# VectorE copies the turned probabilities of the first two row tiles, ScalarE those of the others

## The chip, the cores and the metric

One core of a Trainium2 chip runs the kernel. The metric is the device time of one execution in microseconds (us). A matmul runs on TensorE (PE in the profile), elementwise work on VectorE (DVE) and ScalarE (ACT), indirect transfers are issued by GpSimd (POOL) and most weight loads by SyncE (SP).

## The reference, cut to what matters

Two transformer blocks in a row, 512 tokens of width 1024. The first has a retention half and a sparse-attention half. Of the latter, two branches count here: selected blocks and a window. With 512 tokens all blocks are selected and the window covers everything, so both are causal attention of 8 heads (2 key heads) over 64 columns each, with keys and values of their own:

```
p_slc = masked_softmax(s_slc, smask)
o_slc = jnp.einsum('bgrtks,bgtksd->bgrtd', p_slc, vg)
p_win = masked_softmax(jnp.einsum('bgrtd,bgsd->bgrts', qb, kwb), wmask)
o_win = jnp.einsum('bgrts,bgsd->bgrtd', p_win, vwb)
```

A third branch attends over 31 compressed keys, which a small MLP makes. Everything that follows (output projections, feed-forward, the second block with its 16384 experts) is untouched.

## The kernel before

Each engine has a stream of instructions of its own, in the order in which the program writes them, and waits on semaphores. After the input projection (to about 179 us) comes the attention loop (179 to 308 us), which is written as steps, numbered s, on three engines at once. Its work is cut into 44 **units** (`units`, L588), by branch (22 each), row tile t of 128 tokens, and heads. Row tile 0 has 2 units of 4 heads and 128 keys, row tile 1 has 4 of 2 heads and 256 keys, row tiles 2 and 3 have 8 units of one head with 384 and 512 keys. So units 0 to 5 and 22 to 27 belong to the first two row tiles, and each of these is 512 columns wide.

A unit goes through these stations. Unit u is scored in step u, turned in step u+2, multiplied in step u+3:

- step u, TensorE: scores into PSUM (L2063, the mask at L2065).
- step u, VectorE: the maximum of the scores (L1397), "maximum u" below.
- step u, ScalarE: exponentials and their sums (L967), into one of three SBUF slots.
- step u+2, TensorE: transposes of the probabilities into PSUM bank 3 or 4 (L2131). In row tiles 0 and 1 three matmuls stand ahead of them whose result is not read (`paced`, L2052).
- step u+2: the copy of the turned probabilities from PSUM to SBUF, into one of two slots (`PT`; L959), "copy u" below. Semaphore `at_stored` counts it.
- step u+3, TensorE: the product of the probabilities with the values (L2143), "product u" below. It waits for copy u, and so do the transposes of unit u+2, which use the same bank.

ScalarE's step s is, in this order: copy of unit s-2, exponentials of unit s, now and then a piece for the compressed branch (L972 to L988), and in steps 0 to 3 the high parts of two weight chunks each (`split_high`, L264). VectorE's step s is: maximum of unit s, then the step's other work: group statistics (L1322, L1328), pieces for the compressed branch (L1405 to L1468), in steps 0 to 3 the low parts of weight chunks (`split_low`, L270), and behind the last unit of a row tile the scaling of the output (L1488 to L1497). TensorE's step s is: scores of unit s, in steps 0 to 3 two weight chunks of the compressing MLP (`compress`, which waits for the chunk's low part; step 3 has chunks 6 and 7), pieces for the compressed branch (step 8 transposes at L2074, which wait for VectorE's L1410; steps 30 and 32 transposes of the compressed probabilities at L2109, of which the first wait for VectorE's L1468 and the second for ScalarE's L988), transposes of unit s-2, product of unit s-3.

SP loads a weight chunk into one of four slots when the low part of the chunk three before it is done (L720). The loop ends at the barrier "attention" (L992, L1509, L2147).

Of the kernel before, what the change touches and what calls it, by code (L numbers as in the profile page):

```python
# [149 lines left out]
def build(nc, d):  # L150
# [3 lines left out]
    with ExitStack() as ctx:  # L154
# [13 lines left out]
        def sem(name):  # L168
            if name not in sems:
                sems[name] = ctx.enter_context(nc.semaphore(name))  # L170
            return sems[name]
# [37 lines left out]
        def wait(eng, s, v):  # L209
            if not (isinstance(v, int) and v <= 0):  # L210
                eng.wait_ge(sem(s), v)
# [46 lines left out]
        def split_high(act, c, w=CW):  # L258

            if c[0] >= CHUNKS:  # L260
                return
            act.wait_ge(sem(f"raw_landed{slot(c)}"), landed(c))
            wait(act, "chunk_used", number(c, 1 - RING))
            nc.scalar.activation(WHr[:, slot(c), 0:w], RAW[:, slot(c), 0:w], ACT.Copy).then_inc(sem("high_done"), 1)  # L264
# [318 lines left out]
        PT = W3[:, 1536:2560].rearrange("p (r x) -> p r x", r=2)  # L583
# [4 lines left out]
        units = [(b, t, list(range(h, h + HEADS_OF[t]))) for b in range(2) for t in range(NT) for h in range(0, NH, HEADS_OF[t])]  # L588

        def group_of(u):  # L590
            return NT * units[u][0] + units[u][1]
# [4 lines left out]
        def score_of(s, i):  # L596
            w = (units[s][1] + 1) * P
            return PS[:, s % 3, i * w:(i + 1) * w]

        def turned_of(u):  # L600
            return PS[:, 3 + u % 2, 0:len(units[u][2]) * (units[u][1] + 1) * P]

        def out_bank(u):
            return (5, 7)[group_of(u) % 2]

# [20 lines left out]
        def chunks_at(s):  # L626

            return [2 * s, 2 * s + 1] if s < 4 else []
# [256 lines left out]
        def _(act):  # L885
# [66 lines left out]

            for s in range(len(units) + 2):
                u = s - 2
                if u >= 0:
                    act.wait_ge(sem("at_turned"), u + 1)
                    wait(act, "at_pv", u - 1)
                    src = turned_of(u)
                    nc.scalar.activation(PT[:, u % 2, 0:src.shape[1]], src, ACT.Copy).then_inc(sem("at_stored"), 1)  # L959
                if s < len(units):  # L960
                    b, t, hs = units[s]
                    w = (t + 1) * P
                    act.wait_ge(sem("at_max"), s + 1)
                    wait(act, "at_turned", s - 2)
                    for i, h in enumerate(hs):
                        x = NH * group_of(s) + h
                        last = nc.scalar.activation(EX[:, s % 3, i * w:(i + 1) * w], score_of(s, i), ACT.Exp, bias=nmax[:, x:x + 1],  # L967
                                                    accum_out=zsum[:, x:x + 1])
                    last.then_inc(sem("at_exp"), 1)
                if s == 4:  # L970
                    act.wait_ge(sem("chunk_used"), FIRST["cmp"] + 8)
                    nc.scalar.activation(HU, PS[0:64, 6, :], ACT.Square).then_inc(sem("hidden_act"), 1)  # L972
                if s == 6:
                    act.wait_ge(sem("hidden_dve"), 2)
                    nc.scalar.activation(HT[0:64].rearrange("p w n -> p (w n)"), HU, ACT.Tanh).then_inc(sem("hidden_act"), 1)
                if s == 14:
                    act.wait_ge(sem("hidden_dve"), 1)
                    var = mv.rearrange("p (u s) -> p u s", s=2)[:, :, 1]
                    nc.scalar.activation(var, var, ACT.Sqrt).then_inc(sem("hidden_act"), 1)
                if s == 26:  # L980
                    act.wait_ge(sem("late_shifted"), 1)
                    nc.scalar.activation(E4, E4, ACT.Exp).then_inc(sem("late_exp"), 1)
                    act.wait_ge(sem("late_shifted"), 2)
                    nc.scalar.activation(lbt[:, 4:12], lbt[:, 4:12], ACT.Exp).then_inc(sem("late_exp"), 1)
                if s - 1 in PTC_AT:
                    n = PTC_AT.index(s - 1)
                    act.wait_ge(sem("cmp_pt"), n + 1)
                    nc.scalar.activation(PTC[:, 4 * n:4 * n + 4, :], PS[:, 6, :].rearrange("p (a b) -> p a b", a=4), ACT.Copy)\  # L988
                        .then_inc(sem("cmp_pt_stored"), 1)
                for c in chunks_at(s):  # L990
                    split_high(act, (FIRST["cmp"] + c + LEAD, 0, 0))
# [45 lines left out]
            for m in range(24):  # L1037
# [3 lines left out]
                src = PS[:, m % 4, :]  # L1041
# [191 lines left out]
        def _(dve):  # L1233
# [84 lines left out]
            def group_stats(t):  # L1318
                dve.wait_ge(sem("gn_copied"), t + 1)
                for h in range(RH):  # L1320
                    u = t * 4 + h
                    last = nc.vector.bn_stats(bn6[:, 6 * u:6 * u + 6], Y[:, t, h * P:(h + 1) * P])  # L1322
                if t == NT - 1:
                    link(last)
# [67 lines left out]
            for s in range(len(units) + 3):  # L1392
                if s < len(units):
                    b, t, hs = units[s]
                    x, n, w = NH * group_of(s) + hs[0], len(hs), (t + 1) * P
                    dve.wait_ge(sem("at_scores"), s + 1)
                    nc.vector.tensor_reduce(nmax[:, x:x + n], PS[:, s % 3, 0:n * w].rearrange("p (h k) -> p h k", h=n), AX,  # L1397
                                            ALU.max, negate=True).then_inc(sem("at_max"), 1)
                if s < 4:
                    group_stats(s)  # L1400
                if s == 4:
# [11 lines left out]
                if s == 9:  # L1413
                    dve.wait_ge(sem("mlp_made"), 1)
                    for f in range(2):
                        nc.vector.tensor_scalar(HIDK[:, f, :], PS[:, 6, 64 * f:64 * f + 64], 0.5, None, ALU.mult)
                        for g in range(2):
                            src = PS[:, 6, P + 64 * f + 32 * g:P + 64 * f + 32 * g + 32]
# [60 lines left out]
                u = s - 3  # L1479
                if u >= 0 and ends_group(u):  # L1480
                    b, t, _ = units[u]
                    n = group_of(u)
                    dve.wait_ge(sem("at_pv"), u + 1)
                    if n == 0:
                        dve.wait_ge(sem("gates_mask_ca"), 1)
                        dve.wait_ge(sem("chunk_used"), FIRST["cmp"] + 8)
                    zs = zsum[:, 8 * n:8 * n + 8]
                    link(nc.vector.reciprocal(zs, zs))  # L1488
                    link(nc.vector.tensor_tensor(zs, zs, gates[:, t, 1 + b, :], ALU.mult))
                    ot = OT[:, n % 2, :] if b else Y[:, t, 512:1024]  # L1490
                    nc.vector.tensor_tensor(ot.rearrange("p (h n) -> p h n", h=NH),
                                            PS[:, out_bank(u), :].rearrange("p (h n) -> p h n", h=NH),
                                            zs.unsqueeze(2).to_broadcast([P, NH, DK]), ALU.mult)\
                        .then_inc(sem("at_taken"), 1)
                    if b:
                        dve.wait_ge(sem("at_taken"), n + 1)
                        link(nc.vector.tensor_tensor(Y[:, t, 512:1024], Y[:, t, 512:1024], OT[:, n % 2, :], ALU.add))  # L1497
# [434 lines left out]
        def _(pe):  # L1932
# [122 lines left out]
            for s in range(len(units) + 3):  # L2055
# [78 lines left out]
                if u >= 0:  # L2134
                    b, t, hs = units[u]
                    pe.wait_ge(sem("at_stored"), u + 1)
                    if hs[0] == 0:
                        wait(pe, "at_taken", group_of(u) - 1)
                    for i, h in enumerate(hs):
                        o = (VSL, VWN)[b] + 64 * (h // 4)  # L2140
                        for j in range(t + 1):
                            x = (i * (t + 1) + j) * P
                            last = nc.tensor.matmul(PS[:, out_bank(u), h * DK:(h + 1) * DK], PT[:, u % 2, x:x + P],  # L2143
                                                    PJ[:, j, o:o + DK], start=(j == 0), stop=(j == t))
                    last.then_inc(sem("at_pv"), 1)
# [254 lines left out]
```

## Time and profile before

| | us |
|---|---|
| median of 3 runs | 2421.81 |
| lowest and highest of them | 2419.09, 2422.72 |
| profiled execution, its own time | 2417.92 |
| its span, first to last instruction | 2416.1 |
| TensorE busy (share of the span) | 2329.7 (96%) |
| VectorE busy | 1520.3 (63%) |
| ScalarE busy | 922.2 (38%) |
| mean granted TensorE clock | 0.988 of full |

The shares are those of the whole span; the attention loop is 5% of it, and what its engines wait for is read from the timeline of that stretch. A row of the timeline gives start, duration, engine, line, operation, what it writes and reads, the shape, how many instructions were merged, and in brackets how long the engine had been idle and what released it.

### The profile page before, as it was taken

How to read it: one execution, taken by the hardware profiler on the slowest of the kernel's cores; microseconds unless marked ns; L12 is line 12 of the kernel's file. 1: busy time of each engine (PE TensorE's matmuls, PEld its weight loads, DVE VectorE, ACT ScalarE, POOL GpSimd, SP SyncE). 2: the span in 40 equal slices, each digit the busy share in tenths (PEclk: the TensorE clock that was granted, in tenths of full speed). 3: DMA queues.
4: the chain of work that ended last, by engine and by line, in shares of the span. 5: the costliest groups of instructions: out<-in, count | busy, mean ns of one | idle time of the engine just before them, and what ended most of it. 6: DMA issues, size and time to landing. Idle time of an engine off the chain costs nothing.

```text
span 2416.1 us, 29621 instructions
## 1 busy us (share of the span) xinstructions
PE 2329.7 (96%) x11220; PEld 1951.3 (81%) x11220; DVE 1520.3 (63%) x2588; ACT 922.2 (38%) x1337; POOL 841.6 (35%) x620
## 2 busy tenths in 40 slices
PE   7989888999999999899999999999999999999996
PEld 6879877888887888678888888888888888888884
DVE  4366547777535667467877774552222788888888
ACT  4346534333325435443333333443223333333332
POOL 0030011121000000000048777886760766666651
PEclk9999999999999999999999999999999999999998
DMA  6211045887322221133356666559676999999993
GB/s 217 77 56 62 1 151 164 278 276 236 106 96 79 87 76 64 61 131 101 114 153 145 147 145 134 122 120 275 144 190 224 327 363 357 349 351 364 365 350 130
DMA packets 205116, 434.21 MB, mean 180 GB/s; under 512 B 54113, under 2 KB 104305, under 8 KB 204465
## 3 DMA queue, kind: packets, MB, share of 16 engines
q1 hardware_dynamic: 81840, 251.79, 30.6%
q0 software_dynamic: 72368, 119.73, 18.5%
q10 hardware_dynamic: 50768, 60.82, 7.4%
q8 instruction: 89, 1.46, 0.2%
q14 instruction: 51, 0.41, 0.1%
HBM read 369.22 MB, written 63.05 MB: 179 GB/s over the span
## 4 chain that ended last, share of the span: by engine, by line
PE 92%; DVE 4%; ACT 2%; issue 1%; DMA 1%; POOL 0%; DVEq 0%; SPq 0%; ACTq 0%
PE PS L275 28%; PE PS L276 27%; PE PS L277 27%; PE PS L2200 1%; PE PS L2300 1%; PE PS L2143 1%; PE PS L2063 1%; PE PS L2131 1%; PE PS L2278 1%; ACT A L455 1%; PE PS L1988 0%; DMA RAW<-in_w_in 0%; DVE PS L1861 0%; PE PS L419 0%; DMA RAW<-in_peer_v 0%
## 5 line engine op out<-in xcount | busy, mean ns | idle before, releaser
L270 DVE TENSOR_TENSOR WL<-RAW,WH 128x1024 fp32r<-128x1024 f32 (+1 forms) x414 | 506.0, 1223 | 607.7 <-ACT WH L264 576.9
L275 PE MATMUL PS<-HH,WH 128*128 128x512 f32 x1696 | 669.4, 395 | 8.7 <-DVE HL L436 7.0
L276 PE MATMUL PS<-HL,WH 128*128 128x512 f32 x1696 | 661.5, 390 | 0.0
L277 PE MATMUL PS<-HH,WL 128*128 128x512 f32 x1696 | 661.4, 390 | 0.0
L848 POOL DMA_INDIRECT gates<-A,PLACE x256 | 434.3, 1696 | 332.6 <-DVE PLACE L1792 206.4
L264 ACT ACTIVATE WH<-RAW 128x1024 fp32r<-128x1024 f32 (+1 forms) x414 | 435.1, 1052 | 271.3 <-PE PS L277 235.8
L275 PEld LDWEIGHTS PS<-HH,WH 128*128 128x128 f32 x1696 | 319.4, 188 | 80.6 <-DVE HL L436 10.0
L277 PEld LDWEIGHTS PS<-HH,WL 128*128 128x128 f32 x1696 | 319.2, 188 | 67.2
L276 PEld LDWEIGHTS PS<-HL,WH 128*128 128x128 f32 x1696 | 319.6, 188 | 64.7 <-issue 1.0
L275 PE MATMUL PS<-WH,WGH 128*128 128x512 f32 x768 | 299.1, 389 | 4.6 <-DVE WGL L1845 4.0
L276 PE MATMUL PS<-WL,WGH 128*128 128x512 f32 x768 | 298.8, 389 | 0.0
L277 PE MATMUL PS<-WH,WGL 128*128 128x512 f32 x768 | 298.8, 389 | 0.0
L855 POOL DMA_INDIRECT A<-in_peer_v,V_AT x128 | 176.3, 1377 | 145.9 <-DVE PS L1861 124.0
L275 PEld LDWEIGHTS PS<-WH,WGH 128*128 128x128 f32 x768 | 144.1, 188 | 36.0 <-issue 5.1
L863 POOL DMA_INDIRECT A<-acts,A_AT x128 | 152.9, 1195 | 47.7 <-issue 38.4
L277 PEld LDWEIGHTS PS<-WH,WGL 128*128 128x128 f32 x768 | 144.1, 188 | 30.0
L276 PEld LDWEIGHTS PS<-WL,WGH 128*128 128x128 f32 x768 | 144.2, 188 | 29.9
L1177 ACT ACTIVATE WGH<-A 128x384 fp32r<-128x384 f32 x128 | 67.2, 525 | 254.8 <-DVE A L1842 223.3
L1861 DVE SCALAR_TENSOR_TENSOR PS<-A,PS 128x1024 f32<-128x1024 f32 x127 | 162.9, 1283 | 1.2
L819 POOL DMA_DIRECT2D A<-in_w_ada x48 | 34.0, 710 | 357.0 <-DVE A L1363 190.7
L275 PE MATMUL PS<-WH,HH 128*128 128x512 f32 (+1 forms) x352 | 137.9, 392 | 11.9 <-DVE A L1678 5.5
L276 PE MATMUL PS<-WL,HH 128*128 128x512 f32 (+1 forms) x352 | 136.5, 388 | 0.0
(348 smaller groups left out, 2759.4 us busy)
## 6 DMA issues: line engine op xcount, KB each, us to landing
RAW<-in_peer_u SPq DMA_DIRECT2D x128, 512.0 KB
RAW<-in_peer_v SPq DMA_DIRECT2D x128, 512.0 KB
A<-in_w_ada POOLq DMA_DIRECT2D x48, 512.0 KB, 4.6
A<-gates ACTq DMA_DIRECT2D x32, 768.0 KB
A<-acts ACTq DMA_DIRECT2D x32, 768.0 KB
RAW<-in_ffn_up SPq DMA_DIRECT2D x44, 512.0 KB
gates<-A POOLq DMA_DIRECT2D x16, 1024.0 KB, 6.6
acts<-GATE SPq DMA_DIRECT2D x64, 256.0 KB
```

Source lines behind the costliest of these rows:

```text
L264: nc.scalar.activation(WHr[:, slot(c), 0:w], RAW[:, slot(c), 0:w], ACT.Copy).then_inc(sem("high_done"), 1)
L270: nc.vector.tensor_tensor(WLr[:, slot(c), 0:w], RAW[:, slot(c), 0:w], WH[:, slot(c), 0:w], ALU.subtract).then_inc(sem("low_done"), 1)
L275: nc.tensor.matmul(out, L[0], R[0], start=first, stop=False)
L276: nc.tensor.matmul(out, L[0], R[1], start=False, stop=False)
L277: return nc.tensor.matmul(out, L[1], R[0], start=False, stop=last)
L455: nc.scalar.activation(TMP[:, k % 2, :], PS[:, k, :], ACT.Identity, bias=bias(k), scale=sc)\
L819: pool.dma_start(ADA[:, m % ADAS, :].rearrange("p (k n) -> p k n", k=2), ada[m // 4, m % 4])\
L848: pool.indirect_dma_start(out=gate_list, out_offset=bass.IndirectOffsetOnAxis(ap=PLACE[:, t, u:u + 1], axis=0), in_=SHARES[:, t, u:u + 1], ...
L855: pool.indirect_dma_start(out=ROWS[:, u % SLOTS, :], out_offset=None, in_=dr["peer_v"], in_offset=bass.IndirectOffsetOnAxis(ap=V_AT[:, u:u ...
L863: pool.indirect_dma_start(out=AG[:, u:u + 1], out_offset=None, in_=act_list, in_offset=bass.IndirectOffsetOnAxis(ap=A_AT[:, u:u + 1], axis ...
L1177: nc.scalar.activation(WGHr[:, v % 4, :], WF[:, v % 2, :], ACT.Copy).then_inc(sem("w_high"), 1)
L1861: ins = nc.vector.scalar_tensor_tensor(ACC, row, PW[:, u:u + 1], ACC, ALU.mult, ALU.add)
```

## The change

The copy of unit u moves from ScalarE to VectorE where the unit belongs to row tile 0 or 1: 12 of 44 copies, each 128x512. On VectorE it stands in step u+2 right behind the maximum, ahead of the step's other work, and so waits there for TensorE's transposes of that step. It waits for the same semaphores as before. Where a unit's predecessor is copied by the other engine, both engines wait for the predecessor's copy, so that `at_stored` counts in order. TensorE's and SP's streams are the same.

```
--- before.py
+++ after.py
@@ -599,6 +599,9 @@
 
         def turned_of(u):
             return PS[:, 3 + u % 2, 0:len(units[u][2]) * (units[u][1] + 1) * P]
+
+        def kept_by_dve(u):
+            return u >= 0 and units[u][1] < 2
 
         def out_bank(u):
             return (5, 7)[group_of(u) % 2]
@@ -952,9 +955,11 @@
 
             for s in range(len(units) + 2):
                 u = s - 2
-                if u >= 0:
+                if u >= 0 and not kept_by_dve(u):
                     act.wait_ge(sem("at_turned"), u + 1)
                     wait(act, "at_pv", u - 1)
+                    if kept_by_dve(u - 1):
+                        act.wait_ge(sem("at_stored"), u)
                     src = turned_of(u)
                     nc.scalar.activation(PT[:, u % 2, 0:src.shape[1]], src, ACT.Copy).then_inc(sem("at_stored"), 1)
                 if s < len(units):
@@ -1396,6 +1401,14 @@
                     dve.wait_ge(sem("at_scores"), s + 1)
                     nc.vector.tensor_reduce(nmax[:, x:x + n], PS[:, s % 3, 0:n * w].rearrange("p (h k) -> p h k", h=n), AX,
                                             ALU.max, negate=True).then_inc(sem("at_max"), 1)
+                u = s - 2
+                if 0 <= u < len(units) and kept_by_dve(u):
+                    dve.wait_ge(sem("at_turned"), u + 1)
+                    wait(dve, "at_pv", u - 1)
+                    if not kept_by_dve(u - 1):
+                        wait(dve, "at_stored", u)
+                    src = turned_of(u)
+                    nc.vector.tensor_copy(PT[:, u % 2, 0:src.shape[1]], src).then_inc(sem("at_stored"), 1)
                 if s < 4:
                     group_stats(s)
                 if s == 4:
```

In the rows below and behind, the changed kernel's lines are 3 to 13 higher than those of before (L1402 is L1397, L1411 is the new copy, L1333 is L1328, L1418 to L1423 are L1405 to L1410, L1501 is L1488, L1475 and L1477 are L1462 and L1464).

VectorE, the maximum of step 4 to those of steps 6 and 7, before (A, PS and MISC are the big SBUF region, PSUM and the small SBUF region):

```order
L1397 TENSOR_REDUCE MISC<-PS 128x2
L1328 BN_AGGR MISC<-MISC 128x2 x16
L1331 TENSOR_SCALAR MISC<-MISC 128x16
L1488 RECIPROCAL MISC<-MISC 128x8
L1489 TENSOR_TENSOR MISC<-MISC 128x8
L1491 TENSOR_TENSOR A<-PS,MISC 128x512
L1397 TENSOR_REDUCE MISC<-PS 128x2
L1405 TENSOR_SCALAR HH_scratch<-HH_scratch 64x512
L1406 TENSOR_TENSOR HH_scratch<-PS,HH_scratch 64x512
L1397 TENSOR_REDUCE MISC<-PS 128x1 x2
```

And in the changed kernel:

```order
L1402 TENSOR_REDUCE MISC<-PS 128x2
L1411 COPY A<-PS 128x512
L1333 BN_AGGR MISC<-MISC 128x2 x16
L1336 TENSOR_SCALAR MISC<-MISC 128x16
L1501 RECIPROCAL MISC<-MISC 128x8
L1502 TENSOR_TENSOR MISC<-MISC 128x8
L1504 TENSOR_TENSOR A<-PS,MISC 128x512
L1402 TENSOR_REDUCE MISC<-PS 128x2
L1411 COPY A<-PS 128x512
L1418 TENSOR_SCALAR HH_scratch<-HH_scratch 64x512
L1419 TENSOR_TENSOR HH_scratch<-PS,HH_scratch 64x512
L1402 TENSOR_REDUCE MISC<-PS 128x1
```

One copy stands behind each maximum, ahead of the variance (L1333), of the hidden layer's two instructions (L1418, L1419) and, in step 7, of L1423.

VectorE, from the maximum of step 26 to the one of step 29, before:

```order
L1397 TENSOR_REDUCE MISC<-PS 128x2
L1488 RECIPROCAL MISC<-MISC 128x8
L1489 TENSOR_TENSOR MISC<-MISC 128x8
L1491 TENSOR_TENSOR A<-PS,MISC 128x512
L1497 TENSOR_TENSOR A<-A 128x512
L1397 TENSOR_REDUCE MISC<-PS 128x2
L1462 TENSOR_TENSOR HH_scratch<-HH_scratch,CON 128x256 x4
L1464 TENSOR_REDUCE MISC<-HH_scratch 128x32
L1397 TENSOR_REDUCE MISC<-PS 128x1
L1466 TENSOR_SCALAR MISC<-MISC 128x32
L1467 RECIPROCAL MISC<-MISC 128x32
L1468 TENSOR_TENSOR HH_scratch<-HH_scratch,MISC 128x1024
```

And in the changed kernel:

```order
L1402 TENSOR_REDUCE MISC<-PS 128x2
L1411 COPY A<-PS 128x512
L1501 RECIPROCAL MISC<-MISC 128x8
L1502 TENSOR_TENSOR MISC<-MISC 128x8
L1504 TENSOR_TENSOR A<-PS,MISC 128x512
L1510 TENSOR_TENSOR A<-A 128x512
L1402 TENSOR_REDUCE MISC<-PS 128x2
L1411 COPY A<-PS 128x512
L1475 TENSOR_TENSOR HH_scratch<-HH_scratch,CON 128x256 x4
L1477 TENSOR_REDUCE MISC<-HH_scratch 128x32
L1402 TENSOR_REDUCE MISC<-PS 128x1
L1411 COPY A<-PS 128x512
```

The copies stand ahead of the output's scaling (L1501 to L1510), of the masked exponentials and their sum (L1475, L1477) and of the compressed probabilities' factors (L1479).

## Rows read from the trace of the kernel before

**Rows 1.** The page: chain of waits that ended last, by engine.

```profile
PE 92%; DVE 4%; ACT 2%; issue 1%; DMA 1%; POOL 0%; DVEq 0%; SPq 0%; ACTq 0%
```

**Rows 2.** By line: the copies of turned probabilities, and VectorE's copies from PSUM; ns min/median/max.

```profile
L959 ACT ACTIVATE A<-PS x44: 472/596/600, 195.5 to 305.9; 128x512 f32<-128x512 f32 x28, 128x384 f32<-128x384 f32 x16
...
L1659 DVE COPY A<-PS x4: 278/278/291, 961.4 to 962.0; 128x128 f32<-128x128 f32 x4
```

**Rows 3.** Timeline of VectorE, steps 2 to 7; start us, us, engine, line.

```profile
193.38 0.86 DVE L1322 BATCH_NORM_STATS2 MISC<-A 128x6 f32<-128x128 f32 x4
...
197.95 1.22 DVE L270 TENSOR_TENSOR WL<-RAW,WH 128x1024 fp32r<-128x1024 f32 x1 [2.58 <-ACT WH L264]
...
199.09 0.68 DVE L1397 TENSOR_REDUCE MISC<-PS 128x2 f32<-128x512 f32 x1
...
205.30 0.68 DVE L1397 TENSOR_REDUCE MISC<-PS 128x2 f32<-128x512 f32 x1
...
208.25 0.68 DVE L1397 TENSOR_REDUCE MISC<-PS 128x2 f32<-128x512 f32 x1
...
209.90 1.00 DVE L1397 TENSOR_REDUCE MISC<-PS 128x1 f32<-128x384 f32 x2
...
211.70 0.68 DVE L1410 SCALAR_TENSOR_TENSOR HH_scratch<-HH_scratch,PS 64x512 f32<-64x512 f32 x1 [0.79 <-ACT HH_scratch L975]
```

**Rows 4.** Timeline of ScalarE, copies 0 and 1.

```profile
195.46 0.60 ACT L959 ACTIVATE A<-PS 128x512 f32<-128x512 f32 x1 [2.91 <-PE PS L2131]
...
201.67 0.60 ACT L959 ACTIVATE A<-PS 128x512 f32<-128x512 f32 x1 [2.81 <-PE PS L2131]
```

**Rows 5.** Timeline of TensorE, steps 3 to 8.

```profile
199.23 0.33 PE L275 MATMUL PS<-WH,BLH 128*64 128x256 f32 x1 [1.74 <-DVE WL L270]
...
206.24 1.00 PE L2143 MATMUL PS<-A 128*128 128x64 f32 x8
...
208.39 1.00 PE L2143 MATMUL PS<-A 128*128 128x64 f32 x8
...
212.43 0.46 PE L2074 MATMUL PS<-CON,HH_scratch 64*128 64x64 f32 x4 [0.34 <-DVE HH_scratch L1410]
```

**Rows 6.** Timeline of VectorE, steps 24 to 30.

```profile
253.32 0.74 DVE L1445 TENSOR_TENSOR HH_scratch<-PS,CON 128x256 f32<-128x256 f32 x2
...
254.40 0.20 DVE L1488 RECIPROCAL MISC<-MISC 128x8 f32<-128x8 f32 x1 [0.33 <-PE PS L2143]
...
260.24 0.68 DVE L1397 TENSOR_REDUCE MISC<-PS 128x2 f32<-128x512 f32 x1
...
262.72 0.69 DVE L1397 TENSOR_REDUCE MISC<-PS 128x2 f32<-128x512 f32 x1
...
266.03 0.56 DVE L1397 TENSOR_REDUCE MISC<-PS 128x1 f32<-128x384 f32 x1
...
268.25 0.55 DVE L1397 TENSOR_REDUCE MISC<-PS 128x1 f32<-128x384 f32 x1
...
270.24 0.20 DVE L1488 RECIPROCAL MISC<-MISC 128x8 f32<-128x8 f32 x1 [0.18 <-PE PS L2143]
```

**Rows 7.** Timeline of ScalarE, copy 22.

```profile
253.55 0.60 ACT L959 ACTIVATE A<-PS 128x512 f32<-128x512 f32 x1 [0.39 <-PE PS L2131]
```

**Rows 8.** Timeline of TensorE, steps 27 to 32.

```profile
260.52 1.00 PE L2143 MATMUL PS<-A 128*128 128x64 f32 x8
...
263.56 1.10 PE L2143 MATMUL PS<-A 128*128 128x64 f32 x8 [0.71 <-ACT A L959]
...
265.81 1.00 PE L2143 MATMUL PS<-A 128*128 128x64 f32 x8
...
268.38 0.66 PE L2109 MATMUL PS<-CON,HH_scratch 128*128 128x128 f32 x4 [1.09 <-DVE HH_scratch L1468]
...
274.02 0.63 PE L2109 MATMUL PS<-CON,HH_scratch 128*128 128x128 f32 x4 [1.94 <-ACT HH_scratch L988]
```

**Rows 9.** Windows: 9 us around the slow stretch, busy us of each engine, granted clock.

```profile
274.00:283.00 9.00, 8.98 (x45) 8.53 (x46) 1.12 (x2) 3.58 (x10) 0.00 (x0) 0.62 0.00 0
```

More of the change, by code:

```diff
@@ L601, in turned_of, with kept_by_dve @@
             return PS[:, 3 + u % 2, 0:len(units[u][2]) * (units[u][1] + 1) * P]
+        def kept_by_dve(u):
+            return u >= 0 and units[u][1] < 2
         def out_bank(u):
@@ L954, in _ @@
                 u = s - 2
-                if u >= 0:
+                if u >= 0 and not kept_by_dve(u):
                     act.wait_ge(sem("at_turned"), u + 1)
                     wait(act, "at_pv", u - 1)
+                    if kept_by_dve(u - 1):
+                        act.wait_ge(sem("at_stored"), u)
                     src = turned_of(u)
@@ L1398, in _ @@
                                             ALU.max, negate=True).then_inc(sem("at_max"), 1)
+                u = s - 2
+                if 0 <= u < len(units) and kept_by_dve(u):
+                    dve.wait_ge(sem("at_turned"), u + 1)
+                    wait(dve, "at_pv", u - 1)
+                    if not kept_by_dve(u - 1):
+                        wait(dve, "at_stored", u)
+                    src = turned_of(u)
+                    nc.vector.tensor_copy(PT[:, u % 2, 0:src.shape[1]], src).then_inc(sem("at_stored"), 1)
                 if s < 4:
```

## Prediction

> **What bounds the kernel now.** I read the chain of waits first: TensorE carries 92% of the chain that ended last and VectorE 4% [rows 1]. So time moves only where a TensorE instruction starts later or earlier. Next I asked for the lines of the changed copy: 44 copies at L959, 195.5 to 305.9 us, median 596 ns, of which 12 (units 0 to 5 and 22 to 27) change engine [rows 2]. A TensorE product waited for such a copy once, 0.71 us [rows 8]. Removing ScalarE work is then worth little by itself, and the question is what 12 more copies do to VectorE's in-order stream. For that I read the timeline of each engine in two stretches, steps 2 to 8 (191 to 213 us) and steps 24 to 31 (252 to 271 us). Everything before is untouched, and everything behind starts at the barrier that ends the attention loop, so a lag at its last step moves the rest of the kernel along.
>
> **Price of one copy.** VectorE has no 128x512 copy from PSUM here, but it has a 128x128 one of 278 ns [rows 2]. Its reductions of PSUM take 0.68 us for 512 columns and 0.55 us for 384 [rows 3, 6], some 0.13 us for 128 columns; the small copy and three such steps make 0.68. A following instruction starts about 0.08 us before the recorded end of the one before it (197.95 and 1.22 are followed by 199.09, [rows 3]). So a copy lasts 0.68 us and pushes what is behind it on VectorE by 0.60. Bounds: the ScalarE copy's 0.60 us below, and 0.69 (the longest 512-column reduction of this kind) above; I take 0.68, which both rows give. The Trainium skill (VectorE: DVE Perf Modes, the perf-mode tier table) lists a copy with a PSUM operand at up to twice the rate, while its paragraph on PSUM operands gives fp32 one times; the small copy's 278 ns speaks for the second, and by the first the sum below would be near +2.1 us.
>
> **Units 0 to 5.** TensorE's product of unit u stands one step behind its transposes, about 2.2 us later, so a copy has that much time if its engine is free. ScalarE was. Numbers below are VectorE's times as they would become.
> - Copy 0 starts when its transposes are done, at 195.46, as ScalarE's did [rows 4]. The statistics of step 2, done at 193.38 in the profile, now follow it (196.06, 0.78 to the next), then the two subtractions that make the low parts of compress chunks 6 and 7 (1.14 each): 196.84 and 197.98. TensorE was already waiting 1.74 us for chunk 7 until 199.23 [rows 5]. Now it waits for chunk 6 to 196.84+1.22+0.06 = 198.12, and two chunks at 1.44 us each end at 201.00, where they ended at 200.67: **lag 0.33**. ScalarE makes chunk 7's high part earlier (it stood behind copy 0 and the exponentials that follow it), which buys nothing, since VectorE's in-order low part is now what is late.
> - Copy 1 starts 0.33 behind ScalarE's 201.67 [rows 4], at 202.00. Statistics and two low parts behind it (0.60+0.78+1.14+1.14) put the maximum of step 4 at 205.66; it was at 205.30 [rows 3].
> - Copy 2 follows at 206.26 and ends 206.94. The product of unit 2 stood at 206.24 [rows 5], with the lag at 206.57; it starts 206.98: **lag 0.74**.
> - From one maximum to the next, 205.30 to 208.25 [rows 3], VectorE did 0.60 of maximum and 2.35 of variance and output scaling. So copy 2 leaves at 206.86, the maximum of step 5 is at 209.21, copy 3 runs 209.81 to 210.49. The product of unit 3 stood at 208.39 [rows 5], with the lag at 209.13; it starts 210.53: **lag 2.14**. This is the largest hand-over of the first part.
> - The rest of step 5 (208.25 to 209.90 less 0.60 is 1.05, [rows 3]) and maximum 6 (0.47), copy 4 from 211.93, maximum 7, copy 5 from 213.00, and L1410 from 213.60 to 214.28: its end releases the transposes of the compressed MLP, at 212.43 before [rows 5], at 214.33 now: **lag 1.90**, since that wait of 0.34 gives a little back. From unit 6 on the copies are ScalarE's again and the lag is carried: **+1.9 us**.
>
> **Units 22 to 27.** Times in the profile's frame. VectorE is full here: its two idle times between 252.7 and 270.2 are 0.33 and 0.18 us [rows 6].
> - Copy 22 waits for its transposes to 253.56, where ScalarE's began [rows 7]. It puts the next instruction, L1445, from 253.32 to 254.16; of those 0.84 the 0.40 are free because L1488 had to wait until 254.40 anyway [rows 6]. Behind: +0.44. Copy 23: +1.04 on everything from maximum 26 (260.24, now 261.28).
> - Copy 24 runs 261.88 to 262.56. The product of unit 24 stood at 260.52 [rows 8]: it starts 262.61, **lag 2.09**. Copy 25 (maximum 27 from 262.72 to 264.36) ends 265.64; product 25 from 263.56 to 265.69, lag 2.13; its wait of 0.71 for ScalarE is replaced, not removed.
> - Copy 26 stands behind the masked exponentials and their sum (maximum 28 from 266.03 to 268.27, then 0.48) and ends 269.43; product 26 from 265.81 to 269.48: **lag 3.67**, the worst.
> - The transposes of the compressed probabilities wait for L1468 on VectorE, which has by then five copies ahead of it: 0.44+4x0.60 = 2.84, so 268.38 becomes 271.22 and TensorE gives back 0.83. Copy 27 adds 0.60, 3.44 by then; L1488 stood at 270.24 with 0.18 of idle ahead of it [rows 6] and loses that idle and the overlap of 0.08, so it goes to 273.42. The chain then runs over maximum 31, its exponentials and the stored transposes, all behind L1488: **+3.2 us** at step 32, carried to the end.
>
> **Other edits.** The waits for the copies of the other engine at the borders (units 6, 22 and 28) cost nothing: those copies are over 1.7 us or more before, except copy 27, which ends 272.23 while ScalarE has exponentials until about 272.3. ScalarE loses 12x0.6 us of work that stood off the path. SP's load of the third w_out chunk waits for chunk 6's low part and goes out some 2.7 us later; ScalarE rounds it near 202, with 3.5 us behind it before its next exponentials can start, so I cost it at nothing; uncovered it would add at most the 2.7 us.
>
> **Sum.** 1.9+3.2 = +5.1 us on the profiled execution's 2417.92 us (span 2416.1 and 1.8 around it), which lies 3.9 us under the median of the runs, 2421.81. The forecast of the median is **2426.9 us**. With copies of 0.60 us it would be +4.3, with 0.69 +5.2.
>
> **The rivals.**
> - *A longer slow stretch.* TensorE's clock was at 0.62 of full over 274 to 283 us [rows 9], which is its 1.2 GHz level for 6.8 us, behind an idle time of 1.94 us of TensorE [rows 8]; it cost up to 9x0.38 = 3.4 us. The change adds idle times of 2.1, 0.9 and 1.6 us within nine microseconds ahead of it. One more such stretch gives +8.5, 2430.3 us. Against: the idle 1.74 us of [rows 5] brought none. 17%.
> - *The slow stretch lost.* The same work may fall so that the present stretch does not come: +5.1-3.4 = +1.7, 2423.5 us. 12%. The Trainium skill (TensorE: Matmul & The Clock Gate, its first part) calls the phase of the gate free of the kernel's start; by that either could differ from run to run. No single profile shows that.
> - *Not slower.* ScalarE's relief reaches TensorE while VectorE's copies stay hidden. The price is the two waits of TensorE that ScalarE stood behind, 1.74 and 0.71 us [rows 5, 8]: -2.4, 2419.4 us. It decides at steps 2 and 5: it needs VectorE to have chunk 6 and copy 3 ready when TensorE comes. VectorE's idle 2.58 us before 197.95 [rows 3] speaks for it, its order, with the copy ahead of the low parts, against. 8%.
> - *Copies at twice the rate.* Fixed 0.14 us plus half of 0.54 gives 0.41 us and 0.33 to the next; the same two walks end at +0.6 and +1.5, 2423.9 us. Against: the small copy [rows 2]. 5%.
>
> **How the numbers follow.** A measurement tells about 0.2% from no change, 4.8 us. The forecast gets 55%, and lies so near that bound that only 0.35 of it counts as slower; with the longer stretch's 0.17 that is 0.52. Within are its other 0.20, the lost stretch 0.12, the fast copy 0.05 and 0.06 of the relief: 0.43. Faster are 0.02 of the relief, together with a lost stretch, and 0.03 that I do not see: 0.05. The range, 2421.5 to 2432.0, reaches from just under no change to the added slow stretch with 1.7 us of spread, and leaves the relief out.
>
> **What would show it.** In the changed profile: a 128x512 copy of 0.68 us on VectorE x12; a wait of TensorE for chunk 6 in place of the one for 7; products of units 3, 24 and 26 waiting for a VectorE copy by 1.4, 2.1 and 1.5 us; no wait of that kind for units 0, 1, 5, 22 and 23; the attention loop's last product some 5 us later. If those products start unwaited, or the loop's end has moved by under 2 us at an unchanged clock, the prediction is wrong.

## The result and the profile after

| | us |
|---|---|
| before, median of 20 runs | 2417.70 |
| changed, median of 20 runs | 2423.61 |
| ratio, with its 95% interval | 1.0024 (1.0015 to 1.0033) |
| profiled execution of the changed kernel, its own time | 2421.36 |
| its span | 2419.6 |

One of the 20 runs of the changed kernel took 4684 us and is left out of the ratio. By the ratio the change costs 0.24% of 2417.7, or 5.8 us (3.6 to 8.0); +5.1 was forecast. The other single runs lie between 2417.91 and 2428.65 us, far wider than the effect, so one execution alone could not have shown it.

On TensorE the product L2143 of before is L2156 in the changed kernel, the transposes of the compressed probabilities L2109 are L2122, those of the MLP L2074 are L2087. The page first: engine times, then the chain of waits, as [rows 1].

```profile
PE 2331.0 (96%) x11220; PEld 1952.9 (81%) x11220; DVE 1528.1 (63%) x2600; ACT 915.5 (38%) x1325; POOL 842.0 (35%) x620
...
PE 91%; DVE 4%; ACT 2%; issue 1%; DMA 1%; POOL 0%; DVEq 0%; SPq 0%; ACTq 0%
```

VectorE is 7.8 us busier, ScalarE 6.7 us less busy, and TensorE carries the chain as before. At this resolution there is nothing to see; the change is one of order. The new copy by itself (ns least, median, most), who waited for it, and then all waits of TensorE between 180 and 325 us (us in total, times, longest):

```profile
L1411 DVE COPY A<-PS x12: 673/681/692, 195.4 to 275.0; 128x512 f32<-128x512 f32 x12
...
  PE PS L2156: 3.4, 3
```

```profile
PE PS L2156 <- DVE A L1411: 3.4, 3, 1.9
...
PE PS L275 <- DVE WL L270: 2.0, 1, 2.0
PE PS L2122 <- ACT HH_scratch L993: 1.9, 1, 1.9
```

The copy costs 0.68 us, as priced. Three products of twelve waited for one by the list (products 2, 3 and 24). Where one product had waited for a ScalarE copy by 0.71 us [rows 8], three now wait for VectorE copies by 3.4 us.

Steps 2 to 5 on VectorE, beside [rows 3]:

```profile
195.40 0.69 DVE L1411 COPY A<-PS 128x512 f32<-128x512 f32 x1 [2.00 <-PE PS L2144]
196.01 0.86 DVE L1327 BATCH_NORM_STATS2 MISC<-A 128x6 f32<-128x128 f32 x4
196.79 2.34 DVE L270 TENSOR_TENSOR WL<-RAW,WH 128x1024 fp32r<-128x1024 f32 x2
...
210.78 0.68 DVE L1402 TENSOR_REDUCE MISC<-PS 128x2 f32<-128x512 f32 x1
211.38 0.68 DVE L1411 COPY A<-PS 128x512 f32<-128x512 f32 x1
211.98 0.41 DVE L1418 TENSOR_SCALAR HH_scratch<-HH_scratch 64x512 f32<-64x512 f32 x1
```

The first row is what the diff could not say: VectorE stands idle for 2.00 us at the head of its stream, waiting for transposes, while the statistics and both low parts, which need nothing from them, stand behind the copy. Each copy then takes exactly 0.60 us of the stream (210.78, 211.38, 211.98).

TensorE in the same steps, beside [rows 5]:

```profile
198.05 0.33 PE L275 MATMUL PS<-WH,BLH 128*64 128x256 f32 x1 [2.04 <-DVE WL L270]
...
199.50 0.40 PE L275 MATMUL PS<-WH,BLH 128*64 128x256 f32 x1
...
201.83 0.41 PE L277 MATMUL PS<-WH,BLL 128*64 128x256 f32 x1
...
208.56 1.10 PE L2156 MATMUL PS<-A 128*128 128x64 f32 x8 [0.39 <-DVE A L1411]
...
212.12 1.10 PE L2156 MATMUL PS<-A 128*128 128x64 f32 x8 [1.15 <-DVE A L1411]
...
215.90 0.46 PE L2087 MATMUL PS<-CON,HH_scratch 64*128 64x64 f32 x4
```

The wait of 1.74 us for chunk 7 has become one of 2.04 us for chunk 6 (198.05; forecast 198.12). From 199.5 on the same matmuls come every 0.21 us where they had come every 0.12: TensorE runs at 1.2 GHz, its lower level, until 202.9. That was not forecast at this place. The two product waits for copies 2 and 3 are there, and step 8's transposes stand at 215.90. Its steps lie 0.06 us earlier than those of before (scores of step 2 at 190.94 and 191.00), so the lag is 3.53 us, not 1.90.

VectorE and TensorE in the second stretch, beside [rows 6 to 8]:

```profile
261.62 1.00 PE L2156 MATMUL PS<-A 128*128 128x64 f32 x8
...
266.07 1.10 PE L2156 MATMUL PS<-A 128*128 128x64 f32 x8 [1.90 <-DVE A L1411]
...
269.16 1.97 PE L2156 MATMUL PS<-A 128*128 128x64 f32 x8
...
273.37 1.59 PE L2156 MATMUL PS<-A 128*128 128x64 f32 x8
...
275.26 0.60 PE L2122 MATMUL PS<-CON,HH_scratch 128*128 128x128 f32 x4
...
280.86 0.63 PE L2122 MATMUL PS<-CON,HH_scratch 128*128 128x128 f32 x4 [1.95 <-ACT HH_scratch L993]
```

```profile
265.34 0.68 DVE L1411 COPY A<-PS 128x512 f32<-128x512 f32 x1
...
268.42 0.68 DVE L1411 COPY A<-PS 128x512 f32<-128x512 f32 x1
...
272.20 0.68 DVE L1411 COPY A<-PS 128x512 f32<-128x512 f32 x1
...
277.07 0.20 DVE L1501 RECIPROCAL MISC<-MISC 128x8 f32<-128x8 f32 x1
```

These steps begin 3.48 us later than before (scores of step 24 at 255.27, before 251.79). With that taken off, copies 24, 25 and 26 start at 261.86, 264.94 and 268.72, where 261.88, 264.96 (265.64 less 0.68) and 268.75 (269.43 less 0.68) were forecast. VectorE has lost the idle time ahead of the reciprocal, as forecast. Product 24 waits 1.90 us. Products 25 and 26 show no wait: TensorE is at 1.2 GHz again from 267.7 to 274.5 (products of 1.97 and 1.59 us where 1.00 to 1.10 is usual). Product 25 still starts where it was forecast (269.16, forecast 265.69 plus 3.48), 0.06 us behind the end of its copy; product 26 starts 0.49 us behind the end of its copy, so there TensorE itself is late. The second L2122 lies at 277.38 with the 3.48 off, against 274.02 before: +3.36, forecast +3.2.

Two 30 us windows show the clock (the busy time of each engine, then the granted clock, DMA share and GB/s), for the changed kernel; before, these windows have 1.00 and 0.89:

```profile
190.00:220.00 30.00, 25.92 (x203) 24.82 (x201) 22.13 (x59) 14.77 (x38) 0.00 (x0) 0.94 0.33 106
260.00:290.00 30.00, 25.57 (x169) 24.36 (x168) 21.39 (x46) 12.62 (x37) 0.00 (x0) 0.83 0.00 1
```

So two readings were left to part by experiment. **Theory:** 5.1 us come from VectorE's order, and the clock adds or takes a microsecond or two around it. **Rival:** the clock does it, through the idle times, and the order alone would cost little.

### The profile page after: what moved, and what is told of

It is laid out like the page before. It is cut to its first block, busy times and chain, and to the rows that moved or that the text cites. A ratio compares the mean times of both kernels' runs of the same rounds, so it can differ in the third digit from the quotient of the medians.

```text
span 2419.6 us, 29621 instructions
## 1 busy us (share of the span) xinstructions
PE 2331.0 (96%) x11220; PEld 1952.9 (81%) x11220; DVE 1528.1 (63%) x2600; ACT 915.5 (38%) x1325; POOL 842.0 (35%) x620
## 3 DMA queue, kind: packets, MB, share of 16 engines
q1 hardware_dynamic: 81840, 251.79, 30.6%
## 4 chain that ended last, share of the span: by engine, by line
PE 91%; DVE 4%; ACT 2%; issue 1%; DMA 1%; POOL 0%; DVEq 0%; SPq 0%; ACTq 0%
PE PS L275 28%; PE PS L277 27%; PE PS L276 27%; PE PS L2213 1%; PE PS L2313 1%; PE PS L2156 1%; PE PS L2076 1%; PE PS L2291 1%; PE PS L2144 1%; DMA RAW<-in_w_in 1%; ACT A L455 1%; PE PS L2001 0%; DVE PS L1874 0%; DVE WL L270 0%; PE PS L419 0%
```

## The experiments

A lag below is read from the two profiles, against the kernel before, from the scores of step 2 (first stretch, ends with step 8's transposes) or of step 24 (second stretch). The loop's end is the end of its last product, counted from the scores of step 2. A gain or loss of time in us is worked out from the ratio; the plain difference of the two medians lies up to some 1 us beside it (for the first half below 3.6 in place of 2.7), which is no more than the interval allows.

### Each half alone

The table of the copies on VectorE is cut to units 0 to 5, and to 22 to 27.

```
         def kept_by_dve(u):
-            return u >= 0 and units[u][1] < 2
+            return 0 <= u < 6
```
```
         def kept_by_dve(u):
-            return u >= 0 and units[u][1] < 2
+            return 22 <= u < 28
```

> Only units 0 to 5 are copied by VectorE. My theory (TensorE waits for copies 2 and 3 behind VectorE's in-order work, and for the low part of chunk 6): TensorE's transposes at step 8 come 1.9 us later than before at an unchanged clock, nothing is lost in the second half, median +1.9 us. If the change's loss came from the clock alone, products 2 and 3 would start without a wait of their own and the lag would be under 0.5 us wherever no slow stretch falls into steps 3 to 8.

> Only units 22 to 27 are copied by VectorE. My theory: nothing before step 24; the first transposes of the compressed probabilities 2.8 us later than before (counted from the scores of step 24), the second ones 3.2 us later, median +3.2 us. If only the products' own waits counted and not VectorE's full stream, the lag would be given back by step 32, where TensorE waits 1.9 us anyway, and the median would be within 1 us of before.

Measured: the first half 2420.56 us against 2417.00, ratio 1.0011 (1.0002 to 1.0021), +2.7 us; the second 2419.94, ratio 1.0015 (1.0006 to 1.0025), +3.6 us. Together 6.3, for both at once 5.8. The first half's lag at step 8 is 3.52 us and nothing is added in the second; the second half's lag is 0.00 at step 8, 3.37 at step 30 and 3.32 at step 32. The lags of the changed kernel are 3.53, 3.40 and 3.36. The halves are independent, and both cost.

### The copy twice

Ahead of each VectorE copy stands the same copy once more, into a piece of a weight buffer that is free there.

```
                     src = turned_of(u)
+                    link(nc.vector.tensor_copy(W3[:, 3584:4096], src))
                     nc.vector.tensor_copy(PT[:, u % 2, 0:src.shape[1]], src).then_inc(sem("at_stored"), 1)
```

> The change with every VectorE copy made twice (the first one into unused space, and waited for, so 0.7 us more each). My theory, the same walk with 1.3 us instead of 0.6 per copy: about +6 us at step 8, about +7.4 us more at step 32, median +13 us against before, some +7.5 against the change. If VectorE had slack for the copies, or the loss were the clock's, the second copies would cost less than half of that.

Measured: 2434.34 us, ratio 1.0070 (1.0057 to 1.0083), +17 us. The waits of TensorE for copies rise from 3.4 us in 3 places to 8.9 in 6, and the wait for chunk 6 to 2.8:

```profile
PE PS L2157 <- DVE A L1412: 8.9, 6, 3.5
...
PE PS L275 <- DVE WL L270: 2.8, 1, 2.8
```

12 extra copies of 0.69 us (0.72 with the wait between the two) are 8.6 us of VectorE, 4.3 in each half; above the change it is some 11 us (17 less 5.8), where 7.5 were expected. The lags show where they lie. Step 8 lags 8.22 us (about 6 expected), 4.7 more than in the change; step 32 lags 7.52 (7.4 expected), 4.2 more than in the change. Between the two stretches another 2.05 us is lost, with TensorE's clock at 0.79 of full over 220 to 240 us, where it is 1.00 in the change. So VectorE's time behind a copy is TensorE's time in these steps, about one for one, and most of the expectation's miss lies in the first stretch, where it had left out the change's own slow clock, and in the slow clock behind it.

### The same copies, another place

Units 0 to 5 on VectorE, as in the first half above, but in steps 2 and 3 the copy stands behind the step's statistics and low parts.

```
+                if s >= 4:
+                    copy_turned(s - 2)
                 if s < 4:
                     group_stats(s)
...
                         split_low(dve, (FIRST["cmp"] + c + LEAD - 1, 0, 0))
+                if s < 4:
+                    copy_turned(s - 2)
```

> Units 0 to 5 on VectorE as in the first of these kernels, but in steps 2 and 3 the copy stands behind the step's two low parts instead of ahead of them. ScalarE then makes the high part of chunk 7 early and VectorE can use it. My theory (place in the in-order stream, not the engine, sets the loss): TensorE's wait of 1.7 us for chunk 7 goes, step 8 comes 1.7 to 1.9 us EARLIER than before, median -1.8 us. If 0.68 us copies on VectorE cost by themselves, it would be slower than before by up to 2 us like the first kernel.

Measured: 2414.71 us, ratio 0.9989 (0.9980 to 0.9998), 2.7 us **faster** than before (0.5 to 4.8); the lag at step 8 is -2.05 us. TensorE waits for no chunk any more (it waited 1.74 before and 2.04 in the change). VectorE in steps 2 and 3:

```profile
194.70 0.86 DVE L1327 BATCH_NORM_STATS2 MISC<-A 128x6 f32<-128x128 f32 x4
195.48 2.57 DVE L270 TENSOR_TENSOR WL<-RAW,WH 128x1024 fp32r<-128x1024 f32 x2
197.96 0.68 DVE L1404 COPY A<-PS 128x512 f32<-128x512 f32 x1
```

The same instruction in the same number, on the same engine, with two of the six moved: +2.7 us at the head of the step, -2.7 behind its other work. Some 1.6 us of that difference is the clock's, which falls in step 3 only with the first order; at full clock the lags at step 8 are 1.95 (two experiments below) and -2.05 us. The engine was hardly what cost, in this half; the place was. The gain was possible since ScalarE, without its copies, makes the high parts earlier, which is the relief that the prediction had as a rival.

### The same place on ScalarE

If the place is what counts, the kernel before must gain from it too: no copy changes engine, but in steps 2 and 3 ScalarE's copy stands behind the exponentials and the high parts.

```
+                if s >= 4:
+                    act_copy(s - 2)
                 if s < len(units):
...
                     split_high(act, (FIRST["cmp"] + c + LEAD, 0, 0))
+                if 2 <= s < 4:
+                    act_copy(s - 2)
```

> The kernel before (all copies on ScalarE), with ScalarE's copy in steps 2 and 3 behind its exponentials and its two high parts instead of ahead of them. This is the relief of ScalarE alone, with nothing added to VectorE. Expected: the wait of 1.7 us for chunk 7 goes, -1.8 us at step 8 and in the median. If the rival that ScalarE was never on the path holds, the time is that of before.

Measured: 2415.37 us, ratio 0.9992 (0.9983 to 1.0001), which does not quite exclude no change; the lag at step 8 is -2.42 us in the profile, and the wait for a chunk is gone. So the 1.74 us of [rows 5] were ScalarE's order: chunk 7's high part stood behind a copy that waited for TensorE. Between -2.42 here and -2.05 with the copies on VectorE lie 0.37 us, both at full clock: so much the engine itself costs once the place is good.

### The clock held up: the change

What is the order's share, and what the clock's? TensorE's idle times are filled with matmuls that nothing reads (the program does so elsewhere already), so many that they end about when the wait would: 14 ahead of chunk 6, 9, 15, 6 and 12 ahead of products 3, 24, 25 and 26, and 15 ahead of step 32's transposes.

```
+            PACED_AT = {3: 9, 24: 15, 25: 6, 26: 12}
...
                 for c in chunks_at(s):
+                    if c == 6:
+                        paced(4, 14)
...
+                if s == PTC_AT[1]:
+                    paced(3, 15)
...
                 u = s - 3
+                if u in PACED_AT:
+                    paced((s + 1) % 3, PACED_AT[u])
```

> The change, with matmuls whose result is not read laid into TensorE's known idle times: 14 ahead of chunk 6, 9 ahead of product 3, 15, 6 and 12 ahead of products 24, 25 and 26, and 15 ahead of the transposes of step 32 (0.107 us each, all shorter than the idle time they fill). Theory of the hand-overs plus clock: the products start at the same times from VectorE's copies, the granted clock stays at its upper level from 190 to 310 us, and the slow stretches' cost there goes: about 3 to 5 us less than the change, near or below the kernel before. If the slow stretches had nothing to do with idle time, the time stays that of the change.

The clock is now full in both windows:

```profile
190.00:220.00 30.00, 28.30 (x237) 27.11 (x235) 23.07 (x61) 14.93 (x39) 0.00 (x0) 1.00 0.32 111
260.00:290.00 30.00, 28.45 (x220) 26.51 (x218) 21.36 (x44) 12.64 (x36) 0.00 (x0) 1.00 0.00 1
```

and TensorE's timeline is the prediction's, without its disturbance (L2163 are the products, L2090 step 8's transposes, L2127 those of the compressed probabilities):

```profile
198.18 0.33 PE L275 MATMUL PS<-WH,BLH 128*64 128x256 f32 x1 [0.31 <-DVE WL L270]
...
207.12 1.10 PE L2163 MATMUL PS<-A 128*128 128x64 f32 x8 [0.39 <-DVE A L1411]
...
210.67 1.10 PE L2163 MATMUL PS<-A 128*128 128x64 f32 x8
...
214.45 0.46 PE L2090 MATMUL PS<-CON,HH_scratch 64*128 64x64 f32 x4
...
273.23 0.66 PE L2127 MATMUL PS<-CON,HH_scratch 128*128 128x128 f32 x4 [0.17 <-DVE HH_scratch L1481]
```

The lag at step 8 is 1.95 us (forecast 1.90), at step 30 2.82 (2.84), at step 32 3.18 (3.2). The time however is 2421.50 us, ratio to before 1.0019 (1.0008 to 1.0029): +4.6 us, only some 1 to 2 us under the change, where 3 to 5 were expected. That part of the expectation missed. In the profiles the loop ends 3.27 us earlier than in the change; the part on why the prediction was right says where that went.

### The clock held up: the kernel before

The twin: 13 such matmuls ahead of chunk 7, 15 ahead of step 32's transposes.

```
                 for c in chunks_at(s):
+                    if c == 7:
+                        paced(4, 13)
                     compress(c)
...
+                if s == PTC_AT[1]:
+                    paced(3, 15)
```

> The kernel before, with 13 matmuls whose result is not read ahead of chunk 7 and 15 ahead of the transposes of step 32, in TensorE's idle times. Expected if idle times bring the slow stretches: no slow stretch from 190 to 310 us, some 3 us less than before. Otherwise the time of before.

Measured: 2415.38 us, ratio 0.9997 (0.9988 to 1.0006), no difference that can be told, where some 3 us less were expected, though its loop ends 2.49 us earlier in the profile and the clock is full in both windows. With the kernel above it gives the cleanest figure for the change: at full clock on both sides the loops end 2.64 + 2.49 = 5.13 us apart. The forecast sum was 5.1.

### Both edits on the kernel before

ScalarE's copy behind the other work in steps 2 and 3, and 15 matmuls ahead of step 32's transposes. The edits are those above.

> Both edits on the kernel before: ScalarE's copy behind the high parts in steps 2 and 3, and the 15 matmuls ahead of the transposes of step 32. Expected -1.8 from the first and -3 from the second: some 5 us less than before.

Measured: 2414.90 us, ratio 0.9987 (0.9976 to 0.9997): 3.1 us faster than before and, by the two ratios, 0.37% faster than the change, so it beats both kernels. Some 5 us less were expected, so the clock's part missed here as above. It is not told apart from the kernel with VectorE's copies behind the low parts (0.9989).

### ScalarE's 0.71 us at product 25

The wait of [rows 8] that the change was to take over from ScalarE. In the kernel before, two exponentials of the compressed branch (L982 and L984) are moved from step 26, ahead of copy 25, to step 27, behind it.

```
+                if s == 27:
+                    act.wait_ge(sem("late_shifted"), 1)
+                    nc.scalar.activation(E4, E4, ACT.Exp).then_inc(sem("late_exp"), 1)
...
-                if s == 26:
-                    act.wait_ge(sem("late_shifted"), 1)
-                    nc.scalar.activation(E4, E4, ACT.Exp).then_inc(sem("late_exp"), 1)
...
```

> The kernel before, with ScalarE's two late exponentials (L982, L984) moved from step 26 to step 27, behind copy 25. This takes away the 0.7 us for which product 25 waits for ScalarE, and adds nothing to VectorE. My theory (in steps 25 to 30 VectorE's stream is what is late): product 25 starts some 0.7 us earlier, but the transposes at step 30 wait for VectorE that much longer, and the lag there against before is 0 to +0.2 us; no change in the median. If ScalarE's relief were worth its wait, the transposes of step 30 would come 0.7 us earlier.

Measured: 2417.93 us against 2416.72, ratio 1.0005 (0.9997 to 1.0014), no gain. Product 25 does not wait any more, and the transposes of step 30, L2109, wait 1.94 us where they waited 1.09:

```profile
269.67 1.11 PE L2109 MATMUL PS<-CON,HH_scratch 128*128 128x128 f32 x4 [1.94 <-DVE HH_scratch L1468]
```

The 0.71 us of [rows 8] were slack handed from one wait to the next: VectorE's stream ended the chain here already before the change. Relief of ScalarE had nothing to give in this stretch. (The slow stretch behind it came at another time here, and its clock over 260 to 290 us is 0.89 as before.)

### Both kernels once more

> The changed kernel, profiled once more. Lags at an unchanged clock as before (1.9 and 3.2 us); the slow stretches of TensorE's clock may fall in other places, and step 8 and step 32 then lie elsewhere by up to 1.7 us.

> The kernel before, profiled once more, for the same reason: the same start times between its instructions wherever the clock is at its upper level, the slow stretches possibly elsewhere.

One execution each, profiled. The change: 2422.52 us, lags 3.51, 3.25 and 3.20, clock 0.94 and 0.83 in the two windows, as in its first profile. Before: 2416.78 us, lags of 0.01, but the slow stretch behind step 32 cost less and the loop ended 1.65 us earlier than in the first profile:

```profile
190.00:220.00 30.00, 27.06 (x230) 26.21 (x229) 20.76 (x60) 18.63 (x48) 0.00 (x0) 1.00 0.34 110
260.00:290.00 30.00, 25.03 (x181) 23.46 (x180) 19.82 (x42) 15.95 (x44) 0.00 (x0) 0.94 0.00 1
```

The order repeats to 0.01 us where the clock is full, and the end of the loop moves by 1.7 us with the clock.

## Why the prediction was right

- **Price of the copy.** 0.68 us and a push of 0.60, both as taken, the first from a 128x128 copy and reductions and not from the ScalarE copy. Twice the rate, a rival at 5%, fell with it. The Trainium skill (VectorE: DVE Perf Modes, the perf-mode tier table) has up to twice the rate for a copy with a PSUM operand; this fp32 copy does not come near that bound, and the trace agrees with the page's paragraph on PSUM operands, which gives fp32 one times.
- **Units 0 to 5, +1.9.** Chunk 6 forecast at 198.12; 198.11 found twice (198.05 in the change, 198.18 at full clock, each set to the scores of step 2); lag 1.95 at full clock. The mechanism, a copy that waits at the head of an in-order stream with unrelated work behind it, is shown by moving the copies of steps 2 and 3 alone: the lag of 3.52 became -2.05 us. In the changed kernel itself the term is 3.53: a slow stretch of 3.4 us behind the idle 2.04 adds 1.6. The prediction had the longer idle times in steps 27 to 29 as the danger (17%) and named the 1.74 us of [rows 5] as evidence against; it did not foresee that 2.04 at this place would do it.
- **Product waits.** Forecast 0.41, 1.4, 2.1, 0.75 and 1.5 us for products 2, 3, 24, 25 and 26; found 0.39, 1.15, 1.90, none and none. Copies 24 to 26 start within 0.03 us of the forecast. The waits of products 3 and 24 are as forecast by their start times: product 3 lags product 2 by another 1.41 us, product 24 lies 2.07 later against its step (before 260.52 less 251.79, now 266.07 less 255.27; 2.09 forecast). The listed idle time is shorter, since it is counted from the recorded end of the matmul before, which the next one overlaps. Product 26 alone came late by the slow clock (4.08 us later, 3.67 forecast). With the idle times filled and the clock full, products 24, 25 and 26 start at 264.62, 267.71 and 271.49; with the 2.03 us off by which that kernel's step 24 lies later, these are 262.59, 265.68 and 269.46, forecast 262.61, 265.69 and 269.48.
- **Units 22 to 27, +3.2.** 2.82 at step 30 and 3.18 at step 32 at full clock (forecast 2.84 and 3.2), 3.40 and 3.36 in the change. From there the loop's end lag falls to 2.38: before, the slow stretch of [rows 9] lasts 6.8 us; now one comes at 267.7 and another of 3.4 us at 281.4, so part of what had been paid behind step 32 is paid before it, beside waits.
- **A longer slow stretch, 17%.** It came, if all of the loop is counted: TensorE is at 1.2 GHz for 3.4, 6.8 and 3.4 us of the changed loop, for 6.8 us of the one before. It did not cost the 3.4 us at which the prediction priced it: the loops end 5.92 us apart in the first two profiles, and 5.13 with the clock full on both sides, so the clock's net part in the loop is 0.8 us. By the second two profiles, whose loops end 7.5 us apart, it is 2.4 us.
- **Not slower, 8%.** Half of its mechanism exists: the 1.74 us of [rows 5] are worth 2.0 to 2.4 us at step 8, but only with the copy behind the other work, and the 0.71 us of [rows 8] are worth nothing. The prediction had named that order as what speaks against it.
- **Other edits.** SP's later load was costed at nothing, and the runs bear it out: counted from the loop's end, the output projection's first transposes and first matmuls (3.3 and 12.3 us behind it) start alike in all profiles, within 0.02 us.
- **Sum.** +5.1 forecast, 5.13 at full clock on both sides, +5.8 by the ratio (+3.6 to +8.0 by the interval). The order's part is right by its mechanism. That the whole time lies as near is luck in part: the prediction carried the loop's lag to the end unchanged, while the profiles show the clock adding 0.8 to 2.4 us in the loop and taking 1.3 to 2.6 us back behind it (below). The profiled times of the two kernels differ by 3.4 us in the first pair and by 5.7 us in the second.

**The clock in step 3.** The window 196 to 206 us tells the profiles apart:

| profiles | idle ahead of chunk 6 or 7 | clock, 196 to 206 us |
|---|---|---|
| the change (2), its first half alone, the doubled copies | 2.0, 2.0, 2.8 us | 0.83 each |
| before (2), its second half alone, copy 25 first | 1.7 to 1.8 us | 1.00 each |
| place changed or idle filled (5) | none to 0.3 us | 1.00 each |

Two of these rows, of the change and of the kernel before:

```profile
196.00:206.00 10.00, 7.96 (x57) 7.95 (x57) 6.26 (x14) 3.26 (x7) 0.00 (x0) 0.83 0.33 114
```
```profile
196.00:206.00 10.00, 8.26 (x73) 8.00 (x71) 5.68 (x11) 6.75 (x15) 0.00 (x0) 1.00 0.54 166
```

Four of four against none of nine: with VectorE's copy at the head of the step and the idle time left open the clock falls there. In the one profile with that order and the idle time filled it stays up, which shows the idle time as the cause. What part its length has and what part its place could not be told apart, since no kernel changed one without the other.

**Behind the loop.** Where did the price of the clock go? The stretches behind the loop can be set side by side, each counted from its loop's end. Up to 12 us all profiles are alike. There TensorE resumes, after an idle 5.35 us, at 1.2 GHz in each of them. Before, it stays there for 6.1 us (matmuls every 0.43 us from 319.99 to 326.1), in the change for only 3.3 us (325.85 to 329.1). The windows from 10 to 20 us behind the loop's end, for before, the change, and the change with its idle times filled:

```profile
317.67:327.67 10.00, 7.68 (x21) 6.15 (x22) 4.68 (x7) 1.73 (x3) 2.86 (x4) 0.66 0.57 195
```
```profile
323.53:333.53 10.00, 7.68 (x27) 6.25 (x28) 4.68 (x7) 2.03 (x4) 2.86 (x4) 0.83 0.60 196
```
```profile
320.39:330.39 10.00, 7.68 (x21) 6.10 (x22) 4.68 (x7) 1.73 (x3) 2.87 (x4) 0.66 0.58 193
```

That gives the change 1.28 us back; a second slow stretch, 92 to 94 us behind the loop, gives another 0.68, and places 655 to 743 us behind it 0.39. Up to 1560 us behind the loop the changed kernel is so 2.37 us shorter than the first profile of before (2.60 in its second profile), and 1.3 us shorter than the second profile of before. The change with filled idle times gets none of it: its matmuls there lie within 0.1 us of before's. So the 3.27 us that it had won in the loop shrink to 0.95, and a wait for a weight's low part, 2.01 us where before has 1.10, takes another 0.9 at 1575 us behind the loop. This is why the change with filled idle times gained so little. The kernel before with filled idle times ends its loop 2.49 us earlier than the first profile of before, but only 0.84 us earlier than the second, which fits its small gain. Why the slow stretches end earlier in the change is open.

Runs of one kernel differ by some 10 us in all, with a mean clock of 0.986 for the two slowest and 0.991 for the fastest of the change.

## What to carry to other kernels

Before moving an instruction to another engine, write down what stands behind it in that engine's stream: a copy that waits for TensorE at the head of a step holds back everything unrelated behind it, and here the place decided over the sign (+2.7 and -2.7 us), while the engine at a good place cost 0.4 us. On a stretch where an engine has no idle time each moved instruction costs its full length less the overlap (0.60 us of 0.68), and five of them come out at the next hand-over. An effect of 0.2% took some 20 runs on each side here, and lags read between two profiles at points where the clock is the same. And time won at one place by the clock is booked only at the end of the kernel: here most of it was gone again within 100 us.

## What was not expected of the hardware

TensorE fell to 1.2 GHz 1.4 us after it had resumed from an idle 2.04 us in the middle of a busy stretch (198.05 and 199.5) and stayed there for 3.4 us. It did so in every one of the four profiles of such a program (0.8 to 1.4 us after it had resumed), and never behind an idle 1.74 to 1.8 us a step's part further on. The length of the idle time alone does not tell: with VectorE's copy behind the low parts the 1.95 us ahead of step 32's transposes (273.29) were followed by no slow stretch before 290 us, where in the kernel before the same 1.94 us (274.02) were followed by one within 1.5 us. The Trainium skill (TensorE: Matmul & The Clock Gate, its first part) calls the phase of the gate free of the kernel's start; of this the profiles agree only for the stretch behind step 32, which changed between two profiles of the kernel before (0.89 and 0.94 of full in its window), while the one in step 3 came in all four profiles of three programs.
